# Expert stages with a second gate-up step in front, and attention pairs turned three steps behind their scores

## The diff under test

Pairs: a pair is turned three steps behind its scores (two before), multiplied by the values four steps behind and stored five behind, with four probability buffers instead of three and other PSUM banks; the last steps and the turns and matmuls of the output projection are issued among each other (`nsa_finish`). Experts: the rows to be sorted are rounded during the norm, a quarter at a time, and their rests are taken between other steps; the sorting matmuls are 320 and 320 columns instead of 512 and 128; the top-expert chain is moved forward; the rests of the first expert's first unit are taken by GpSimd (`moe_pool`); gate-up runs a step ahead for the first eight steps; the combine weights are sorted as split fp32r parts instead of float32; the units of an expert keep the slots of the expert before; and the stick-breaking stage's first weights are split inside the last expert step. Cut to its core:

```diff
         def round_half(act, name, h):
             if h == 0:
-                split_slot[name] = len(split_order) % 3
+                last = split_order[-1] if split_order else None
+                if name[0] == "ex" and name[2]:
+                    split_slot[name] = split_slot["ex", name[1], name[2] - 1, name[3]]
+                else:
+                    split_slot[name] = (split_slot[last] + 1) % 3 if split_order else 0
+                before_it[name] = [u for u in split_order if split_slot[u] == split_slot[name]][-1:]
                 split_order.append(name)
                 if name in after_peer:
                     act.wait_ge(*psum.at(("y", after_peer[name], 47)))
-            at = split_order.index(name)
-            if at >= 3:
-                act.wait_ge(*psum.at((split_order[at - 3], "used", h)))
+            for u in before_it[name]:
+                act.wait_ge(*psum.at((u, "used", h)))
             h_, l_, i_ = parts(name, h)
             act.wait_ge(*ready[name, h])
             act.activation(h_, i_, ACT.Copy).then_inc(*hi.next((name, h)))
...
+        by_pool = {("ex", l, 0, 0) for l in range(2)}
...
         def norm_act(act, name):
             for q in range(4):
                 turn_act(act, name, q, 4 + q)
+                if name in SORTED:
+                    sorted_rows_act(act, SORTED[name], name, q)
...
         def score_bank(i):
-            return (0, 1, 6, 7)[i % 4]
+            return i % 4
...
-            return scr[:, 12080 + 384 * (i % 3):12464 + 384 * (i % 3)]
+            a = (12080, 12464, 12848, 7344)[i % 4]
+            return scr[:, a:a + 384]
...
-            i = s - 2
+            i = s - 3
             if 0 <= i < NP:
-                b = 2 + i % 2
+                b = 6 + i % 2
                 take(pe, b)
...
-            for s in range(NP + 3):
+            for s in range(NP - 1):
                 if s == 1:
                     cmp_out_pe(pe)
-                busy(pe, 3 if s < 3 else 0)
+                if s < 3:
+                    busy(pe, 3)
                 pair_pe(pe, s)
-            psum.close(("end", "nsa"))
 
...
+        def nsa_finish(e, name, following):
+            marks = ([(gps, ("pair_added", 15))], [(gps, ("pair_added", 15))],
+                     [(vec, ("pair_stored", i)) for i in range(16, 20)], [(vec, ("pair_stored", i)) for i in range(20, 24)])
+
+            def turn_rows(k):
+                out_turn(e, name, k, marks[k], (1, 3, 6, 7)[k])
+            if e.name == "P":
+                pair_pe(e, NP - 1)
+                turn_rows(0)
+                pair_pe(e, NP)
+                turn_rows(1)
+                pair_pe(e, NP + 1)
+                out_half(e, name, 0, 0, following)
+                pair_pe(e, NP + 2)
+                out_half(e, name, 0, 1, following)
+                pair_pe(e, NP + 3)
+                turn_rows(2)
+                out_both(e, name, 1, following)
+                turn_rows(3)
+            elif e.name == "A":
+                pair_act(e, NP - 1)
+                pair_act(e, NP)
...
-        STREAM = []
-        for n_ in range(16):
-            if n_ < 4:
-                STREAM += [(n_, 0), (n_, 1), (n_, 2)]
-            else:
-                STREAM += [(n_, 0), (n_, 1)] + ([(n_ - 1, 2)] if n_ > 4 else [])
+        STREAM = [(0, 0), (0, 1), (0, 2)]
+        for n_ in range(1, 16):
+            STREAM += [(n_, 0), (n_, 1)] + ([(n_ - 1, 2)] if n_ > 1 else [])
...
-            for i in range(20):
+            gate_up_pe(pe, l, 0)
+            gate_up_pe(pe, l, 1)
+            turned_slots_pe(pe, l)
+            hidden_turn_pe(pe, l, 0)
+            for i in range(1, 9):
+                if i < 8:
+                    gate_up_pe(pe, l, i + 1)
+                hidden_turn_pe(pe, l, i)
+                down_pe(pe, l, i - 1)
+            for i in range(9, 20):
                 gate_up_pe(pe, l, i)
-                if i == 0:
-                    turned_slots_pe(pe, l)
                 if i == 9:
                     unsort_pe(pe, l, 0)
                     unsort_pe(pe, l, 1)
-                if i in (13, 17):
-                    unsort_pe(pe, l, i // 4 - 1)
-                if i:
-                    down_pe(pe, l, i - 1)
+                if i == 13:
+                    unsort_pe(pe, l, 2)
+                down_pe(pe, l, i - 1)
                 hidden_turn_pe(pe, l, i)
+            unsort_pe(pe, l, 3)
             down_pe(pe, l, 19)
             unsort_pe(pe, l, 4)
 
+        def gu_bank(i):
+            return 6 if i < 8 and i % 2 else 4
+
...
-                        pe.matmul(bank(b), x, P01[:, t, 0:512], first, final)
-                        ins = pe.matmul(bank(b + 1)[:, 0:128], x, P01[:, t, 512:640], first, final)
+                        for i in range(2):
+                            ins = pe.matmul(bank(b + i)[:, 0:320], x, P01[:, t, 320 * i:320 * i + 320], first, final)
...
-                    ins = pe.matmul(bank(3)[:, 4 * b:4 * b + 4], P01[:, t, 128 * b:128 * b + 128].bitcast(F32), cmb[:, t, :],
-                                    t == 0, t == 1)
+                    ins = pe.matmul(bank(3)[:, 8 * b:8 * b + 8], P01[:, t, 128 * b:128 * b + 128], cmbr[:, t, :], t == 0, t == 1)
...
-            if n < 4 and b == 0:
-                return [], [((n, 2), h) for h in range(2)] if n else []
             nxt = [((n + 1, k), h) for k in range(2) for h in range(2)] if n < 15 else []
-            dn = [((n, 2), h) for h in range(2)] if n >= 4 else []
+            dn = [((n, 2), h) for h in range(2)] if n else []
+            if n < 4:
+                return [], nxt[2:] + dn if b else nxt[0:2]
             if n == 4:
                 return [], nxt + dn
             return nxt[0:3], nxt[3:] + dn
...
+        def sorted_rows_act(act, l, xk, q):
+            d = slice(256 * q, 256 * q + 256)
+            act.wait_ge(*vec.at((xk, "x", q, 1)))
+            act.activation(xrow[:, :, 0, d], xb[:, :, d], ACT.Copy).then_inc(*hi.next(("xrow", l, q)))
...
-            act.activation(w2, w2, ACT.Exp).then_inc(*acted.next(("w2", l)))
+                act.activation(two(xsr[:, 0, c, :]), sorted_in(c), ACT.Copy).then_inc(*acted.next(("xs", l, c)))
+                if 2 <= c < 6:
+                    round_half(act, ("ex", l, 0, c // 2 - 1), c % 2)
+                if c == 3:
+                    act.wait_ge(*vec.at(("w2", l)))
+                    act.activation(w2, w2, ACT.Exp).then_inc(*acted.next(("w2", l)))
             round_unit(act, ("ex", l, 0, 2))
             for i in range(20):
                 ahead, behind = moved(i)
...
+                if i == 19 and l == 0:
+                    round_unit(act, NEXT["x5m"][0])
...
+        def moe_pool(pool, l):
+            rest_unit(pool, ("ex", l, 0, 0))
+
+        def sorted_rows_dve(dve, l, q):
+            d = slice(256 * q, 256 * q + 256)
+            dve.wait_ge(*hi.at(("xrow", l, q)))
+            dve.tensor_tensor(xrow[:, :, 1, d], xb[:, :, d], xrow[:, :, 0, d].bitcast(F32), ALU.subtract).then_inc(
+                *vec.next(("xrow", l, q)))
...
+            dve.tensor_tensor(e4, g4, wide(m_), ALU.subtract).then_inc(*vec.next(("e4", l)))
+            dve.wait_ge(*vec.at(("oh", l)))
+            for t in range(2):
+                dve.tensor_tensor(sel[:, t, :, :], lg[:, t, 4:20].rearrange("p (g e) -> p e g", g=4),
+                                  oh1[:, t, :].unsqueeze(1).to_broadcast([128, 4, 4]), ALU.mult).then_inc(*vec.next(("sel", l)))
+            dve.wait_ge(*vec.at(("sel", l)))
+            dve.reduce(L4, sel, ALU.add).then_inc(*vec.next(("L4", l)))
+            sorted_rows_dve(dve, l, 0)
 
...
-            step(dve, dve.tensor_copy(cnt, bank(2)[:, 8:12]))
+            cnt = bank(2)[:, 8:12]
...
-            step(dve, dve.tensor_scalar(base, row4, most, None, ALU.is_gt))
-            step(dve, dve.tensor_tensor(base, row4, base, ALU.subtract))
-            step(dve, dve.tensor_scalar(base, base, 128.0, 256.0, ALU.mult, ALU.add))
-            step(dve, dve.tensor_scalar(big_, row4, most, None, ALU.is_equal))
-            step(dve, dve.tensor_tensor(big_, big_, base, ALU.mult))
-            step(dve, dve.tensor_tensor(base, base, big_, ALU.subtract))
+            step(dve, dve.tensor_scalar(base, row4, most, -1.0, ALU.is_gt, ALU.mult))
+            step(dve, dve.stt(base, base, 2.0, row4, ALU.add, ALU.add))
+            step(dve, dve.stt(base, row4, most, base, ALU.not_equal, ALU.mult))
+            step(dve, dve.tensor_scalar(base, base, 128.0, None, ALU.mult))
...
+            sorted_rows_dve(dve, l, 1)
+            step(dve, dve.reduce(m1, L4, ALU.max))
+            step(dve, first(o1, L4, m1))
             for c in range(8):
                 dve.wait_ge(*acted.at(("xs", l, c)))
-                dve.tensor_tensor(xsr[:, 1, c, :], bank(PERM[c], 2)[:, 0:640], xsr[:, 0, c, :].bitcast(F32),
+                dve.tensor_tensor(two(xsr[:, 1, c, :]), sorted_in(c), two(xsr[:, 0, c, :].bitcast(F32)),
```

(157 more changed lines are left out.)

33 lines of the change are left out of this document (17 added, 16 removed).

## What the kernel has to compute

```python
def second_block(x, ...):
    for layer in range(2):
        if layer == 0: mix = nsa_moba_mixer(x, ...)      # projections, 24 head pairs of attention, @ w_out
        else:          mix = stick_breaking_mixer(x, ...)
        x = layer_norm(DEEPNORM_ALPHA * x + mix, ...)
        x = layer_norm(DEEPNORM_ALPHA * x + hierarchical_moe(x, ...), ...)

def hierarchical_moe(x, w_grp, b_grp, w_rt, b_rt, w_gate, w_up, w_down):
    p_grp = softmax(x @ w_grp + b_grp)                   # 4 groups
    g, w_g = argmax(p_grp), max(p_grp)                   # one group a token
    logits = (einsum('bsd,gde->bsge', x, w_rt) + b_rt)[group g]   # 4 experts a group
    top_val, top_idx = top_k(logits, 2)
    combine = one_hot(g * 4 + top_idx, 16) * (softmax(top_val) * w_g)   # summed over the 2
    h = silu(x @ w_gate[e]) * (x @ w_up[e])              # hidden 256, for each expert e
    return sum_e (h * combine[:, e]) @ w_down[e]
```

## Where the time went without the edit

| what | value |
|---|---|
| time, median of 3 | 2760.17 us (2748.70 to 2790.65) |
| the profiled execution's own time | 2751.64 us |
| its span | 2750.0 us |
| TensorE busy (PE) | 2659.9 us, 97% |
| VectorE busy (DVE) | 1886.9 us, 69% |
| ScalarE busy (ACT) | 1339.9 us, 49% |
| GpSimd busy (POOL) | 156.4 us, 6% |
| DMA, mean | 175 GB/s |
| mean granted TensorE clock | 0.989 |
| shares of the chain that ended last | TensorE 84%, issue 9%, VectorE 5%, ScalarE 2%, GpSimd 1% |

### Its profile

The page is one execution under the profiler, slowest core; times in us unless marked ns, Lnnn a source line. Parts: engine busy times, 40 slices in busy tenths (PEclk is TensorE's granted clock), DMA queues, the critical chain, the costliest instruction groups (busy, mean ns, idle before and its releaser), DMA issues.

```text
span 2750.0 us, 42954 instructions
## 1 busy us (share of the span) xinstructions
PE 2659.9 (97%) x17035; PEld 2357.2 (86%) x17035; DVE 1886.9 (69%) x3592; ACT 1339.9 (49%) x2155; POOL 156.4 (6%) x135
## 2 busy tenths in 40 slices
PE   7999999999999999999999999999999899899997
PEld 7889999998888888799999988888787778787776
DVE  5667888965555655769789655556766669556588
ACT  4434554445554534446444454455335457363465
POOL 0006100000000001043000000000011000000000
PEclk9999999999999999999999999999999999999999
DMA  6354544455555644445544555556531569423486
GB/s 223 93 196 140 180 162 154 158 180 191 193 192 194 225 163 139 133 140 183 163 160 154 174 188 194 195 192 208 176 125 25 173 226 355 164 78 94 165 302 233
DMA packets 175415, 480.04 MB, mean 175 GB/s; under 512 B 27232, under 2 KB 43504, under 8 KB 175216
## 3 DMA queue, kind: packets, MB, share of 16 engines
q1 hardware_dynamic: 172048, 474.34, 51.4%
q10 hardware_dynamic: 3168, 2.97, 0.4%
HBM read 475.67 MB, written 1.57 MB: 174 GB/s over the span
## 4 chain that ended last, share of the span: by engine, by line
PE 84%; issue 9%; DVE 5%; ACT 2%; POOL 1%; DMA 0%; ACTq 0%; POOLq 0%; SPq 0%; DVEq 0%
PE ps L135 82%; PE ps L138 1%; DVE big L163 1%; DVE spl L155 1%; DVE st L183 1%; DVE xb L163 0%; ACT big L141 0%; ACT spl L141 0%; POOL big L155 0%; DVE big L155 0%; DVE xr L155 0%; ACT xr L141 0%; DMA ring<-in_w_mem_kv_dram 0%; ACT L141 0%; POOL st L155 0%
## 5 line engine op out<-in xcount | busy, mean ns | idle before, releaser
L141 ACT ACTIVATE whi<-ring 128x1024 fp32r<-128x1024 f32 x512 | 543.0, 1061 | 679.6 <-PE ps L135 679.4
L155 DVE TENSOR_TENSOR ring_rest<-ring,whi 128x1024 fp32r<-128x1024 f32 x468 | 572.1, 1223 | 347.2 <-ACT whi L141 347.1
L135 PE MATMUL ps<-xr,whi 128*128 128x256 f32 x4096 | 745.8, 284 | 0.5 <-ACT big L141 0.4
L135 PEld LDWEIGHTS ps<-xr,whi 128*128 128x128 f32 x4096 | 637.6, 192 | 1.4 <-ACT big L141 1.3
L135 PE MATMUL ps<-whi,Ar 128*128 128x512 f32 x2048 | 630.8, 389 | 0.0
L135 PE MATMUL ps<-xr,ring_rest 128*128 128x256 f32 x2048 | 579.1, 283 | 0.0
L155 DVE TENSOR_TENSOR spl<-ring,spl 128x1024 fp32r<-128x1024 f32 (+3 forms) x384 | 435.4, 1163 | 103.4 <-ACT spl L141 93.3
L135 PEld LDWEIGHTS ps<-whi,Ar 128*128 128x128 f32 x2048 | 384.4, 188 | 79.8
L141 ACT ACTIVATE spl<-ring 128x1024 fp32r<-128x1024 f32 (+3 forms) x384 | 373.3, 1008 | 87.6 <-PE ps L135 76.0
L135 PE MATMUL ps<-ring_rest,Ar 128*128 128x512 f32 x1024 | 398.4, 389 | 0.0
L135 PEld LDWEIGHTS ps<-xr,ring_rest 128*128 128x128 f32 x2048 | 392.6, 192 | 0.0
(11 more groups left out here) (135 smaller groups left out, 2323.5 us busy)
## 6 DMA issues: line engine op xcount, KB each, us to landing
ring<-in_peer_u_dram SPq DMA_DIRECT2D x256, 512.0 KB, 3.5
ring<-in_peer_v_dram SPq DMA_DIRECT2D x256, 512.0 KB, 3.5
ring<-in_moe_gate_up_dram SPq DMA_DIRECT2D x128, 512.0 KB, 5.1
ring<-in_moe_w_down_dram SPq DMA_DIRECT2D x64, 512.0 KB, 5.2
ring<-in_peer_w_q_dram SPq DMA_DIRECT2D x32, 512.0 KB, 5.0
ring<-in_sb_w_in_dram SPq DMA_DIRECT2D x24, 512.0 KB, 4.6
ring<-in_ab_w_in_dram SPq DMA_DIRECT2D x20, 512.0 KB, 5.8
ring<-in_w_out_dram SPq DMA_DIRECT2D x16, 512.0 KB, 4.6
```

Source lines behind the costliest of these rows:

```text
L135: return self.e.matmul(o, l, r, start=start, stop=stop)
L141: return self.e.activation(o, i, f, **k)
L155: return self.e.tensor_tensor(o, a, b, op)
```

## Forecast, written ahead of the run

The prediction took TensorE, 97% busy, to bound the kernel. Pairs 8 us, expert entries 20 us and exit 4 us sum to 32 us, plus a few for the clock: from 2751 us to 2715 us, range 2697 to 2737.

## Timing with the edit

The kernel now needs 0.97% less time.

The changed kernel takes 2726.95 us (median of 10 runs, 2718.56 to 2738.80) against 2751.80 us of the kernel before in the same comparison: a ratio of 0.9903, 95% interval 0.9884 to 0.9923. The profiled execution has a span of 2722.6 us where before had 2750.0 us.

The account below looks back on a forecast made before the run.

Parts of the forecast that it names:

- Pairs: Selected-attention pairs: turning a step later fills six row-maxima waits, placing the output projection among the last pairs another; about 8 us.
- Rounding of the sorted rows: Expert entry, twice: this rounding, 1.06 us on ScalarE and 1.66 us on VectorE, leaves the chain; about 2.5 us.
- Sorting matmuls: Expert entry, twice: the 64 matmuls of 11.10 us, half of them 128 columns wide, lose about 1 us by being equal.
- Combine wait and matmuls: After the first gate-up step: a second step covers most of 4.07 us, half the matmuls save 2.5 us; counted 5 us.
- the forecast's sum for the entry: Entry of the two expert stages, all its savings together: 10 us a stage, 20 us in all.
- The wait at the fifth expert: Each expert stage: TensorE's wait of 2.19 us there mostly goes; 1.5 us.
- Exit: Expert exit, once: 4.63 us of weight splitting ahead of the norm moves under matmuls; 4 us.
- A few us for the clock, added at the end: Added to the 32 us sum for the granted clock, which stood at 0.80 around the expert entry; size only "a few".
- The slower case: GpSimd's first-gate-weight splitting holds the first gate-up step back over 20 us a stage; about 2765 us; slower by over 2% 0.04.

## Afterwards

### Why the prediction held in its range and missed in its terms

**The main cause.** The kernel went from 2751.80 to 2726.95 us because TensorE waits less at stage borders and does less work there, or does it at the higher clock. In the profiles the span fell by 27.4 us; TensorE's idle time fell by 15.0 us of it (90.1 to 75.1 us) and its busy time by 12.4 us. By place it is 13.0 us between the first and the tenth gate-up step of the two expert stages (87.0 and 87.2 us to 81.0 and 80.2 us), 7.0 us in the pair stage with its output projection, 5.1 us between the norm and the first gate-up step of both stages, 2.0 us at the exit of the first expert stage, 0.3 us elsewhere, gains and losses together. The forecast of 2715 us (2697 to 2737) was 12 us too fast; its range, 40 us wide, held the result. The terms that were too large are the rounding of the sorted rows, the splits at the exit and the sum added for the clock.

**Pairs, 8 us forecast: 7.0 us in this profile, 3 to 7 us by the execution.** The six waits for row maxima, 6.4 us together, went, and the projection starts without the wait for rounding. With the pairs put back the stretch was 75.01 us again, but the median rose by 1.9 us only. A new wait of 1.72 us came at the third pair: the projection's first weights are split on VectorE there, 1.22 us a half, ahead of the maxima. Behind that wait the clock sometimes falls: the same pair code took 68.0 us with the clock at 1.00 from 2060 to 2070 us, 69.0 us with 0.92, and 72.2 us in two runs with 0.54 and 0.50. With that split seven steps later the wait moved with it, 1.20 us.

**Rounding of the sorted rows, 2.5 us a stage forecast: 0.6 us.** This step read the chain of waits as if all of a removed link were saved. The group matmuls came 16.12 us behind the norm's fillers before and 15.56 us after, 0.56 us less. Before, TensorE's logits and their turn ran beside the rounding and ended at 2136.64 us, only 0.7 us before VectorE was done with it and took them (2137.34 us). Another 0.5 us came from the shorter chain of small operations behind them, which the forecast had left out (5.28 to 4.76 us).

**Sorting matmuls, 1 us a stage forecast: 1.5 us** (10.94 to 9.46 us up to the first gate-up step). No run put this step or the rounding back alone, so for these two the stretches are the evidence; in all six profiled kernels that have both, the sum of the two stretches in the first expert stage was 29.8 us, against 32.3 us before.

**Combine wait and matmuls, 5 us a stage forecast, 6.5 us with the wait at the fifth expert: 6.0 and 7.0 us, in part for another reason.** The forecast priced the wait and the matmuls apart, 2.5 us for halving matmuls that took 4.42 us. With float32 matmuls put back behind two gate-up steps, 20 of them take 2.29 us, 115 ns each, against 1.17 us for the 10 new ones: halving is worth 1.1 us. The rest of the 4.42 us was the clock: granted 0.67 from 2160 to 2170 us before, the average of time at 2.4 GHz and at 1.2 GHz, behind a wait of 4.07 us. With that wait filled by 18 filler matmuls in the kernel before, the matmuls took 2.40 us, the next gate-up step 5.72 instead of 6.92 us, and the stretch 83.59 instead of 86.98 us, with no work taken away. The second gate-up step does the same with useful work; without it, and without the order of weights and slots that goes with it, the stretches were 84.2 and 84.3 us, with a wait of 2.05 us and a next step of 8.07 us. The rest of the gain, from the shorter chain ahead of the combine weights and from GpSimd's part of the splitting, was not taken back alone. The clock is not all won back: behind waits of 0.26 and 0.70 us the gate-up step that follows the combine matmuls still took 7.33 us in the first stage, with 0.83 granted from 2160 to 2170 us. So the forecast's sum for the entry came out in part by luck: halving was priced at more than twice its worth, and the clock made up for it. The Trainium skill, in TensorE: Matmul & The Clock Gate, section Part 1: The HAM clock gate, says that throttled is the default state and activity releases it, and that the moment of the change differs between runs. The traces fit both: the same 20 matmuls took 4.42 us behind the wait and 2.40 us behind fillers, and the same pairs took 68.0 us in one run and 72.2 us in another.

**The wait at the fifth expert, 1.5 us a stage forecast: 0.3 us of waiting, and 1.7 us of clock that this term did not count.** 2.19 us went, but 1.89 us came at the turn just ahead, where the step ahead runs out: its operand stands behind the split of a block's sums on ScalarE and VectorE. What changed more is the work behind the wait: the tenth gate-up step took 7.30 and 7.35 us before and 5.60 us after, a gain that falls into the next stretch. That depends on the execution too: in ten stages of five profiled kernels with the 1.89 us wait, the matmuls right behind it took 3.0 us in six and 4.4 to 4.6 us in four.

**Exit, 4 us forecast: 2.0 us between the profiles, 1.4 to 4.0 us by putting the splits back.** The step took the splits, 4.63 us on the chain before, to run free under matmuls. Only half of them do. Two of the four stand on VectorE ahead of the last turned rows, and TensorE's last down step needs these rows: it waits 2.94 us for them, 0.68 us with the splits put back. In the changed kernel's profile the down matmuls behind that wait then took 4.37 instead of 3.02 us at the lower clock; the norm gained 4.9 us and the last step lost 3.4 us against the run with the splits put back. In two other runs with the same exit these matmuls took 3.0 us behind the same wait, and the gain was 3.3 and 4.0 us. Of the 2.0 us between the profiles, 1.7 us are the tenth gate-up step, which this stretch begins with.

**A few us for the clock, added at the end: in part counted twice.** The 2.5 us for halving the combine matmuls already held 1.4 us of clock. Beside it the clock gave back the 1.7 us a stage at the tenth gate-up step, and it took some elsewhere: in the stick-breaking stage 12 matmuls behind a wait of 3.19 us took 4.46 us before, 5.46 us after, and 3.00 us in the run with the pairs put back.

**The slower case** did not come. GpSimd split both halves of the first gate weights in 5.34 us, and the first gate-up step waited 0.76 us against 0.30 us before. Its time of 2765 us asks for more than it says: 20 us lost in each of two stages, against a forecast gain of 36 us, ends near 2755 us, and 2765 us takes 25 us a stage.

### What to carry to other kernels

Price a wait of TensorE with the matmuls behind it: compare their mean with the same matmuls elsewhere, and ask whether the work is slow or its clock is. A link taken off the chain saves only the distance to the next chain, so look at what runs beside it before counting its length. Work moved out of one gap goes into another place of the same engine: check what that engine owes there first, as VectorE owed the turned rows at the exit and the row maxima in the pairs. Where the clock falls behind a wait in some executions only, one profile does not price a move: compare the same stretch in several.

### What the runs showed of the hardware that was not expected

The same wait on TensorE was followed by a lower clock in one execution and not in another. Behind the wait of 1.72 us at the third pair the clock fell for long in two of four profiles that have it: windows from 2060 to 2070 us of the changed kernel, and of the run with the next weights split ahead of the norm, whose pair code is the same (us; busy us of PE, PEld, DVE, ACT, POOL with counts; granted clock; DMA share; GB/s):

```profile
2060.00:2070.00 10.00, 9.62 (x87) 8.21 (x86) 8.79 (x52) 7.52 (x31) 2.73 (x6) 1.00 0.26 50
```

```profile
2060.00:2070.00 10.00, 10.00 (x51) 8.46 (x50) 5.40 (x35) 5.66 (x22) 1.82 (x4) 0.50 0.19 21
```

TensorE is busy all through the second window and gets through 51 matmuls instead of 87.

GpSimd held VectorE up. VectorE's and GpSimd's timelines of the changed kernel at the expert entry:

```profile
2146.07 1.96 DVE L155 TENSOR_TENSOR spl<-ring,spl 128x1024 fp32r<-128x1024 f32 x1
2147.95 1.54 DVE L155 TENSOR_TENSOR grouped<-ps,grouped 128x640 fp32r<-128x640 f32 x2
2149.41 1.21 DVE L155 TENSOR_TENSOR spl<-ring,spl 128x1024 fp32r<-128x1024 f32 x1
```

```profile
2141.61 5.34 POOL L155 TENSOR_TENSOR spl<-ring,spl 128x1024 fp32r<-128x1024 f32 x2 [22.68 <-ACT spl L141]
```

The split that began while GpSimd worked took 1.96 us, the next one 1.21 us; the first ended 1.08 us behind GpSimd's end (2148.03 against 2146.95). It is so in all six profiled kernels in which GpSimd has this split: VectorE's took 1.50 to 1.96 us there, by how early it began, and ended 1.08 or 1.09 us behind GpSimd's end each time. The Trainium skill, in SBUF — State Buffer, section SBUF: two separate sides, says that a VectorE instruction with two SBUF inputs and a GpSimd instruction that reads SBUF take a shared port pair in turn, each for a whole instruction. The traces agree: 0.75 us lost on that split, and VectorE's operations with one input from PSUM, 0.82 us each, kept their time. No run took GpSimd's part away alone.
